# Attention of the even layer: six query/key buffers, side units paced over all steps, and an earlier start of the output projection

**Profiler page.** How to read it: one execution, slowest core, us unless ns; L and a number is a source line. 1 busy time by engine, 2 the same in 40 slices (tenths; PEclk the granted TensorE clock), 3 DMA queues, 4 the chain that set the end, 5 groups by cost and what they waited for, 6 DMA issues and landing times.

```text
span 2710.1 us, 46147 instructions; the slowest of 8 cores (2704.3 to 2710.1 us)
## 1 busy us (share of the span) xinstructions
PE 2594.3 (96%) x15779; PEld 1449.8 (53%) x15779; DVE 1228.2 (45%) x2266; ACT 767.1 (28%) x1457; POOL 249.7 (9%) x369
## 2 busy tenths in 40 slices
PE   6999999998898889999999999999999889999998
PEld 3555555554454445555555555555555545555554
DVE  4333243757666735334243532424476652423426
ACT  5110102334766653110102311010252451010013
POOL 2320210040001000000000000000001200000000
PEclk9999999998999999999999999999999989999999
DMA  6532314154214202221322213132272663132123
GB/s 157 91 56 45 64 33 76 53 54 80 32 37 80 51 32 41 42 48 24 51 36 35 36 32 53 19 51 47 64 192 66 162 114 59 17 63 36 24 32 126
DMA packets 120828, 163.31 MB, mean 60 GB/s; under 512 B 50624, under 2 KB 91488, under 8 KB 120096
## 3 DMA queue, kind: packets, MB, share of 16 engines
q0 software_dynamic: 49728, 90.14, 21.6%
q1 hardware_dynamic: 69728, 68.50, 8.7%
q10 hardware_dynamic: 1152, 1.70, 0.2%
HBM read 209.19 MB, written 39.52 MB: 92 GB/s over the span
## 4 chain that ended last, share of the span: by engine, by line
PE 86%; DVE 4%; DMA 3%; issue 3%; ACT 2%; SPq 1%; POOL 1%; DVEq 0%; ACTq 0%; POOLq 0%
PE ps L598 86%; DVE arena L1588 1%; DVE arena L1354 1%; DMA xT<-x_kept 1%; DMA kT<-arena 1%; DMA xT<-xT_in 0%; DMA vv<-arena 0%; SPq L2207 0%; ACT arena L1180 0%; DVE arena L1651 0%; POOL arena L1893 0%; DMA yd_phases<-arena 0%; DMA xT<-arena 0%; DMA yT<-arena 0%; ACT arena L1193 0%
## 5 line engine op out<-in xcount | busy, mean ns | idle before, releaser
L598 PE MATMUL ps<-arena,poolA 128*128 128x416 bf16 (+1 forms) x8480 | 1517.8, 339 | 19.1 <-DVE arena L1558 7.7
L598 PEld LDWEIGHTS ps<-arena,poolA 128*128 128x128 bf16 x8480 | 830.1, 98 | 680.1 <-issue 41.0
L598 PE MATMUL ps<-arena,poolB 128*128 128x416 bf16 (+2 forms) x4128 | 718.5, 333 | 9.7 <-DVE xT L1808 8.3
L1385 DVE TENSOR_TENSOR arena<-ps,arena 128x416 bf16<-128x416 f32 (+1 forms) x440 | 258.4, 588 | 932.4 <-PE ps L598 931.0
L1094 ACT ACTIVATE arena<-ps 128x416 bf16<-128x416 f32 (+1 forms) x440 | 226.0, 514 | 1405.0 <-PE ps L598 1394.7
L598 PEld LDWEIGHTS ps<-arena,poolB 128*128 128x128 bf16 x4128 | 394.9, 98 | 319.2 <-issue 16.4
L1402 DVE SCALAR_TENSOR_TENSOR xT<-ps,xT 128x416 f32<-128x416 f32 (+1 forms) x640 | 375.9, 588 | 205.9 <-PE ps L598 205.7
L598 PE MATMUL ps<-xT 128*128 128x128 bf16 (+4 forms) x848 | 199.5, 313 | 33.5 <-DVE arena L1588 10.3
L1588 DVE TENSOR_REDUCE arena<-ps 128x1 f32<-128x512 f32 (+2 forms) x320 | 174.8, 603 | 52.0 <-PE ps L598 50.4
L1354 DVE SCALAR_TENSOR_TENSOR arena<-xT,pv_sb,arena 128x416 bf16<-128x416 f32 (+3 forms) x280 | 173.7, 652 | 48.5 <-ACT arena L1071 46.1
L1925 POOL DMA_DIRECT2D poolA<-wgu x88 | 48.0, 547 | 1588.6 <-PE ps L598 1543.8
(11 more groups left out here) (155 smaller groups left out, 844.7 us busy)
## 6 DMA issues: line engine op xcount, KB each, us to landing
poolA<-wgu POOLq DMA_DIRECT2D x88, 512.0 KB, 5.7
poolB<-wd POOLq DMA_DIRECT2D x88, 256.0 KB, 9.8
xT<-xT_in SPq DMA_DIRECT2D x32, 208.0 KB, 12.9
yT<-arena SPq DMA_DIRECT2D x32, 208.0 KB, 2.0
toeplitz<-arena SPq DMA_DIRECT2D x32, 160.0 KB, 6.2
poolA<-ewa POOLq DMA_DIRECT2D x10, 512.0 KB, 7.6
xT<-toeplitz SPq DMA_DIRECT2D x4, 1280.0 KB, 19.5
x_kept<-xT SPq DMA_DIRECT2D x4, 1248.0 KB, 6.0
```

The costliest lines, as they stand in the source:

```text
L598: return pe.matmul(out, lhsT=lhsT, rhs=rhs, start=start, stop=stop, skip_group_check=True)
L1385: dve.tensor_tensor(out=hT[gi % 2][:, fl, t0:t0 + m], in0=PS[2 + b][:, :m], in1=sg[b][:, :m], op=ALU.mult).then_inc(*sig("h", "h", i, f, t))
```

**Timings so far.**

| what | value |
|---|---|
| time, median of 3 runs | 2716.49 us (lowest 2715.86) |
| the profiled execution: own time | 2711.66 us |
| its span, slowest core (core 2) | 2710.1 us |
| TensorE busy | 2594.3 us, 96% |
| VectorE busy | 1228.2 us, 45% |
| ScalarE busy | 767.1 us, 28% |
| GpSimd busy | 249.7 us, 9% |
| mean granted TensorE clock, 8 cores | 0.985 to 0.988 |
| the attention stage | about 600 to 980 us of the span |

**Reference program.**

```python
x += 0.5 * swiglu(rmsnorm(x))
z = rmsnorm(x) @ w_in                      # 1024 -> xa, gb, gc, q, k, v (512 each), fl (8)
logf = log_sigmoid(fl + b_f);  c = cumsum(logf)
s = q @ k.T * 64 ** -0.5 + c_q - c_k       # per head
s = where(key_pos <= query_pos, s, -inf)
yb = softmax(s) @ v
y = concat([ya, yb]) @ w_out               # ya: the gated short convolution
x += y
```

**Change tried.** There are six buffers of queries and keys, in chunks 2 to 7 of `xT` (`HELD` 2, `HOME`), so chunks 2 and 3 are saved and restored too. Side units are placed at fractional step numbers over all 360 steps (`paced`), the maxima of head h from step 45(h-2)+24 to 45(h-1)+24; projections and values are spread in the same way. The units before the first step are merged by position, with four projection units of pair 1 among them. The bank of the samples' output is skipped by the next four side units. Four of the 40 pieces of the output projection (`EARLY_OUT`: output chunks 0 to 3 of the first 416 columns) are placed into head 7. GpSimd clears the rows of six buffers, two of them before the remaining weights are asked for. The forget sums' DMAs of a head share one semaphore.

```diff
-HELD = 4
+HELD = 2
+HOME = [6, 7, 4, 5, 2, 3]
-NQ = 4
-MAIN = 28
+NQ = 6
+EARLY_OUT = 4
+def paced(units, first, last):
+    total = sum(cost(u) for u in units)
+    done = 0
+    out = []
+    for u in units:
+        out.append((first + (last - first) * done / total, u))
+        done += cost(u)
+    return out
+def first_units():
...
+    n = len(units)
+    at = [(i + 0.5, 2, u) for i, u in enumerate(units)]
+    at += [(n * (0.4 + 0.6 * (i + 0.5) / 13), 0, u) for i, u in enumerate(value_units(0)[:13])]
+    at += [(n * (0.6 + 0.4 * (i + 0.5) / 4), 1, u) for i, u in enumerate(proj_units(1)[:4])]
+    return [u for _, _, u in sorted(at, key=lambda x: x[:2])] + [("mtr", 0, 0, 0)] + value_units(0)[13:]
 def attn_order():
-    values = [("v", j, 0, 0) for j in range(17)]
-    order = mixed(first_pair(), values[:11]) + values[11:13] + [("mtr", 0, 0, 0)] + values[13:]
...
+    for h in range(1, 8):
+        first, last = (NSTEP * (h - 2) + 24 if h > 1 else 0), NSTEP * (h - 1) + 24
+        at += [(s, 0, u) for s, u in paced(max_units(h), first, last)]
+        at.append((last + 2, 0, ("mtr", h, 0, 0)))
+    at += [(s, 1, u) for s, u in paced(proj_units(1)[4:], 0, 20)]
+    at += [(s, 1, u) for s, u in paced(proj_units(2), 24, 98)]
+    at += [(s, 1, u) for s, u in paced(value_units(1), 100, 148)]
+    at += [(s, 1, u) for s, u in paced(proj_units(3), 130, 190)]
+    at += [(s, 1, u) for s, u in paced([("out", c, 0, 0) for c in range(EARLY_OUT)], 7 * NSTEP + 9, 8 * NSTEP - 2)]
 def with_banks(order):
+    samples_in, units_left = None, 0
...
+            if W_BANKS[n % 3] == samples_in and units_left > 0:
+                n += 1
             bank = W_BANKS[n % 3]
             n += 1
+            units_left -= 1
+            if kind == "pv":
+                samples_in, units_left = bank, 4
@@ TensorE, the walk over the order
-                            pe.wait_ge(*of("c in", i))
                             pe.wait_ge(*of("cs in", i))
...
+                    elif kind == "out":
+                        if i == 0:
+                            out_begins()
+                        out_chunk(i, j, wb)
@@ GpSimd
+            clear_rows(0)
+            clear_rows(1)
...
             load(n_aug, n_aug + 2)
+            clear_rows(2)
+            clear_rows(3)
+            pool.wait_ge(*of("aug1", 3, 1))
             pool.wait_ge(*of("acc", 3, 4, 2))
...
+            pool.wait_ge(*of("x put", 4, 1))
+            clear_rows(4)
+            clear_rows(5)
+            pool.wait_ge(*of("aug1", 5, 1))
             load(n_aug + 2, n_even)
@@ SyncE
-                sp.dma_start(out=xe_d[:, :, t0:t0 + n], in_=xT[:, HELD:DC, t0:t0 + n]).then_inc(*dsig("mv2_5", "x put", t))
+                sp.dma_start(out=xe_d[:, 2:6, t0:t0 + n], in_=xT[:, 4:DC, t0:t0 + n]).then_inc(*dsig("mv2_5", "x put", t, 0))
+            sp.dma_start(out=xe_d[:, 0:2, :], in_=xT[:, HELD:4, :]).then_inc(*dsig("mv1_2", "x put", 4, 1))
```

More of the change, by code:

```diff
@@ L108, in proj_units, with value_units @@
     return [(kind, p, t, 0) for t in range(5) for kind in ("pq", "pk")]
[L111 to L119, removed]
+def value_units(half):
+    return [("v", j, half, 0) for j in range(17)]
 def cost(unit):
@@ L126, in cost @@
         return 60 if k < j // 4 else 20 + 13 * (j % 4)
-    return {"pq": 140, "pk": 140, "v": 87, "p1s": 70, "p1n": 30, "mfin": 40, "mtr": 30}[kind]
-def spread(units, n):
+    return {"pq": 140, "pk": 140, "v": 87, "out": 140, "p1s": 70, "p1n": 10, "mfin": 30}[kind]
+def paced(units, first, last):
     total = sum(cost(u) for u in units)
-    runs = [[] for _ in range(n)]
     done = 0
+    out = []
     for u in units:
-        runs[min(n - 1, done * n // total)].append(u)
+        out.append((first + (last - first) * done / total, u))
@@ L137, in spread @@
         done += cost(u)
[L138 to L151, removed]
-    return out
[L155 to L175, removed]
@@ L178, in attn_order @@
-def attn_order():
-    values = [("v", j, 0, 0) for j in range(17)]
-    order = mixed(first_pair(), values[:11]) + values[11:13] + [("mtr", 0, 0, 0)] + values[13:]
[L182 to L192, removed]
+    return out
@@ new lines, in first_units @@
+def first_units():
+    rest = max_units(0)
+    units = []
+    for t, (t0, n) in enumerate(TT):
+        units += proj_units(0)[2 * t:2 * t + 2]
+        while rest[0][0] == "p1" and 128 * (rest[0][2] + 1) <= t0:
+            units.append(rest.pop(0))
+    units += rest
+    n = len(units)
[3 more added lines that the diff above has]
+    return [u for _, _, u in sorted(at, key=lambda x: x[:2])] + [("mtr", 0, 0, 0)] + value_units(0)[13:]
@@ new lines, in attn_order @@
+def attn_order():
+    at = []
+    for h in range(1, 8):
[7 more added lines that the diff above has]
+    at += [(s, 1, u) for s, u in paced([("out", c, 0, 0) for c in range(EARLY_OUT)], 7 * NSTEP + 9, 8 * NSTEP - 2)]
+    at.sort(key=lambda x: x[:2])
+    steps = [(h, s) for h in range(8) for s in range(NSTEP)]
+    order = first_units() + [("qk", 0, s, 0) for s in range(AHEAD)]
+    for n, (h, s) in enumerate(steps):
+        here = [u for place, _, u in at if n <= place < n + 1]
+        order += here[:1]
+        if n + AHEAD < len(steps):
+            order.append(("qk", *steps[n + AHEAD], 0))
+        order += here[1:] + [("pv", h, s, 0)]
@@ L199, in with_banks @@
     n = 0
+    samples_in, units_left = None, 0
     for kind, i, j, k in order:
         bank = None
-        if kind in ("pq", "pk", "p1", "p1s", "p1n", "mtr") or (kind == "v" and j == 1) or (kind == "pv" and STEPS[j][0] == 4):
+        if kind in ("pq", "pk", "p1", "p1s", "p1n", "mtr", "out") or (kind == "v" and j == 1) or (kind == "pv" and STEPS[j][0] == 4):
+            if W_BANKS[n % 3] == samples_in and units_left > 0:
+                n += 1
             bank = W_BANKS[n % 3]
             n += 1
+            units_left -= 1
+            if kind == "pv":
+                samples_in, units_left = bank, 4
         elif kind == "v":
@@ L430, in build_program @@
         qk_home = xT[:, HELD:DC, :].rearrange("p c n -> p (c n)").bitcast(BF16)
-        Qa = [qk_home[:, NT * 2 * k:NT * (2 * k + 1)] for k in range(NQ)]
-        Ka = [qk_home[:, NT * (2 * k + 1):NT * (2 * k + 2)] for k in range(NQ)]
+        Qa = [qk_home[:, NT * 2 * (c - HELD):NT * (2 * (c - HELD) + 1)] for c in HOME]
+        Ka = [qk_home[:, NT * (2 * (c - HELD) + 1):NT * (2 * (c - HELD) + 2)] for c in HOME]
         pT = [cv.bf16(512) for _ in range(4)]
@@ L675, in ffn, with out_begins @@
                         tail([1, 3, 4, 6][i], tile_fn, [lambda: conv_tile(0, 0), lambda: ffn_first(2), odd_first, None][i])
-            def even_out():
-                banks = (3, 7, 0, 1, 2, 4, 5)
-                srcs = [yaT[:, k, :] for k in range(4)] + [ybT[:, k, :] for k in range(4)]
+            def out_begins():
                 for name in [("ewoa", 0), ("ewoa", 1)] + [("ewo", k) for k in range(4, 8)]:
@@ L683, in even_out, with out_chunk @@
                 pe.wait_ge(*of("ya", 3, 4))
+                pe.wait_ge(*of("yb", 7, 0))
+            def out_chunk(c, t, b):
+                t0, n = TT[t]
+                srcs = [yaT[:, k, :] for k in range(4)] + [ybT[:, k, :] for k in range(4)]
+                take(b, ("pres", "yb", c, t))
+                for k in range(8):
+                    ins = mm(PS[b][:, :n], wB(("ewo", k))[:, c * 128:(c + 1) * 128], srcs[k][:, t0:t0 + n], k == 0, k == 7)
+                ins.then_inc(*sig(f"ps{b}", "py", "yb", c, t))
+            def even_out():
+                banks = (3, 7, 0, 1, 2, 4, 5)
                 def tile_fn(t):
-                    t0, n = TT[t]
                     pe.wait_ge(*of("yb", 7, t))
-                    for c in range(DC):
-                        b = banks[count["y"] % 7]
+                    for c in range(EARLY_OUT if t == 0 else 0, DC):
+                        out_chunk(c, t, banks[count["y"] % 7])
                         count["y"] += 1
[L691 to L694, removed]
                 tail(2, tile_fn, lambda: ffn_first(1))
@@ L1419, in ffn, with out_sum @@
                              [conv_first, lambda: ffn_first(2), None, None][i])
+            def out_sum(c, t):
+                t0, m = TT[t]
+                key = ("py", "yb", c, t)
+                b = int(T.get(key)[0][2]) if key in known else 4
+                dve.wait_ge(*of(*key))
+                if c >= HELD and t == 0:
+                    dve.wait_ge(*of("x get", c))
+                dve.tensor_tensor(out=xT[:, c, t0:t0 + m], in0=PS[b][:, :m], in1=xT[:, c, t0:t0 + m],
+                                  op=ALU.add).then_inc(*sig("res", "pres", "yb", c, t))
             def even_out():
                 def one(c, t):
[L1423 to L1430, removed]
+                    if t > 0 or c >= EARLY_OUT:
+                        out_sum(c, t)
                 tail(2, one, False, lambda: ffn_first(1))
@@ L1613, in even_attn @@
```

(42 more changed lines are left out.)

**After the run.** The kernel now needs 1.3% less time.

The changed kernel takes 2681.77 us (median; lowest 2680.26), the kernel before 2716.18 us on the same chip: a ratio of 0.9872, 95% interval 0.985 to 0.9895, or about 34 us less. Ratios and comparisons here use undisturbed executions alone. The profiled execution's span is 2681.1 us on its slowest core (core 7), and 2668.3 to 2681.1 over the cores.

A forecast was written before the change was run, and what follows sets the result against it. The prediction took TensorE to set the pace where the change acts, with about 49 us of waits between 600 and 1000 us. Terms of 12 + 3 + 3 + 5 + 4 = 27 us off 2716 gave 2689 us, range 2669 to 2714.

The forecast's parts named there:

- The turn around the samples' bank: Head changes, normalising on VectorE: skipping the bank that the samples' output occupies takes away 12 of 13.2 us of TensorE waits.
- The maxima's reductions: Waits on VectorE's row maxima, 11.4 us in 26, largely in the first head's preparation: spacing them out saves 3 us.
- The maxima's DMA: Row of query maxima coming by DMA, 5.1 us in three waits: starting it with some 16 steps of room saves 3 us.
- The output pieces in head 7: Last head, held up by exponentials: four output projection chunks of 1.57 us each fill about 5 us of idle TensorE.
- The clock: Attention stretches with granted clock 0.91 and 0.83: a steadier stream gives back 4 us, an estimate.
- The way to the slower side: Attention: GpSimd's extra clearing delays the first head, evenly spread maxima delay banks in every head; time ends at 2726 us.

**Why the prediction came out right, and what its sum had wrong.**

**The main cause** of the 34 us is that side units are spread evenly over the attention steps. With everything else of the change in place and only the units back in their old places (and no early output pieces), the kernel took 0.9942 of the time before; with the even places 0.987, about 20 us less. The rest came from skipping the bank of the samples' output (about 11 us when put alone into the kernel before) and perhaps from the six buffers (4 us, not clear of noise). Of the placing, the even rate of the row maxima is the larger part: packing each head's 40 reductions into 28 steps of 37 cost 15 us by the times and 14.9 us between two marks of the traces. Over the six heads concerned, the 28 crowded steps took 25 us more and the nine others only 10 us less; VectorE was busy for 79% of the former and 39% of the latter, where evenly placed it was at 78% and 79%. TensorE's waits on the maxima after the first head's preparation were 7.2 us packed and 0.8 evenly placed, so 6.4 of the 15 us show as such waits. How all of the rest comes about is not shown.

**The time.** Forecast 2689 us in 2669 to 2714, measured 2681.8; 27 us were expected and 34 came. The direction and the stage were right. The largest term of the sum, the bank of the samples' output, was not the main cause, and the even rate of the maxima, which was, stood there at 3 us. That the sum came near is in part luck: terms that were too large and too small made up for each other, as follows.

**The turn around the samples' bank, 12 us expected.** It was to come from waits (13.2 us in seven, of which 12 would go). Put alone into the kernel before, the skip gave about 11 us (ratio 0.9958, interval 0.9943 to 0.9973), but by another way: the waits fell only to 7.0 us, and the clock gave 5 us more (16.3 to 11.1 us lost to it). The prediction took the seven waits for seven changes of heads; the last, 1.7 us, is at the end of the eighth head, where the output projection begins, and it was still there after the change (1.6 us). With the units evenly placed, taking the skip away cost only 4.9 us between two marks of the traces, as the longest wait was then 1.6 us, not 2.7. So the term came out right only for the skip alone, and does not add to the placing.

**The maxima's reductions, 3 us expected.** This is the step that failed. The prediction put the 11.4 us of waits on them down largely to the preparation of the first head, and counted a quarter. About half of them (5.4 us, on the slowest core) lay there, and there the change gave about what was counted: the mark ahead of the first step came 3.0 us later with four projection units (6.3 us) more done. The other half came within the heads, nearly all of it in three of them (1.6 to 1.8 us each). All of them fell to 1.2 us, and what hung on the rate was more than the waits of the row: the 15 us above. A pace of work that changes is not priced by one wait's row.

**Values.** The second half of them is not in the sum at all. With their old groups put back, eight of them within 9 steps, TensorE waited up to 5.1 us on ScalarE's copy of them, and the clock was lower behind. ScalarE itself stood idle there, 6.23 us on one core, for the DMA that empties its staging buffers: what an even rate saves here is a wait on a transfer, not time of ScalarE. The old groups cost 5.4 us between the marks, though the times alone (0.9887 against 0.9872) do not separate the two.

**The maxima's DMA, 3 us expected.** Its waits (5.1 us in three) are gone; with the six buffers, the skip and the old places, 3.2 us of them were left. The prediction said 16 steps of room; it is 8, where it was 5. No run took this part alone.

**The output pieces in head 7, 5 us expected.** They gave 0.9 us between two marks, and nothing that the times show. Four pieces are 6.3 us of TensorE, but head 7 grew by 4.4 us and the rest behind it shrank by 5.3. The waits on the exponentials there fell only from 6.1 to 4.8 us. A piece of eight matmuls (1.57 us) is longer than any one wait (at most 1.36 us), so most of it delays the next scores. This is how the numbers are read here; no run tried shorter pieces.

**The clock, 4 us expected.** The granted clock between 596 and 984 us fell short of full by 16.3 us in the mean of the cores before and by 3.2 us after: 13 us came back, beside 18 us of idle time. This term was too small by three times; 5 us of it came with the skip alone, and 6 us with the even places (8.8 to 2.6 us). The falls in the rows read follow waits: in the kernel before, one of 0.81 and one of 2.34 us were followed by a granted clock of 0.50, and the eight matmuls behind took 2.93 us in place of 1.57. The Trainium skill, in "TensorE: Matmul & The Clock Gate", section "A second HAM failure mode: psum-queue depth-cycling", states that frequent small idle times between groups of matmuls make the gate fall and rise again, and that throughput drops by it; this trace agrees, with clocks of 0.50 behind such waits. In this stage idle time and clock came back together, 31 us of both for 18 us of idle time.

**The way to the slower side.** GpSimd's extra clearing was feared to hold up the first head, and evenly spread maxima to delay banks in every head. GpSimd was busy 16.10 of 20 us as attention began, up from 9.70. The kernel with the same clearing and the old places had the mark ahead of the first step at 640.9 us, where the kernel before had it at 643.0, so the clearing held up nothing that can be seen. The maxima did the opposite of what was feared: evenly spread, they are the larger part of the gain.

**What was given back.** The stage and what follows it were 36 us ahead at a mark in the odd layer, the end 32 us. TensorE's waits on residual chunks that come back by DMA grew from 15.2 to 17.8 us in the mean of the cores. Why was not tried. The prediction took nothing off its sum for such waits, and widened its range for them instead.

**What to carry to other kernels.**

Where several engines take turns at the same steps, try an even rate of side work over all steps: here the steps crowded with one engine's work lost 25 us and the thin ones gave back 10, and the waits in the profile showed only some of it. When an engine's copy is named as what TensorE waited for, look at what that engine itself waited for. Look for the unit that is packed most tightly, not for the wait that is longest. A step that is to fill "idle" time wants a look at how long the single waits are: here each was shorter than the step, and the step gained next to nothing.

**What the runs showed of the hardware that was not expected.**

The clock fell on short waits. In the kernel before, TensorE waited 0.81 and 2.34 us at the first change of heads, and from 696 to 700 us the granted clock was 0.50, that is 1.2 GHz; no wait on the samples' bank in the whole stage was longer than 2.7 us. Not every such wait brought it down: one of 1.28 us at the second change of heads did so on no core. In the changed kernel with the plain turn of banks, the six waits at changes of heads (0.9 to 1.5 us) left the clock at 1.00 on every core, and the seventh, 1.56 us at the end of the eighth head, had 0.50 beside it on six of the eight cores.

The start of attention has a wait that the change made longer: the copy of projected keys on VectorE waits for the DMA that writes the keys out, and TensorE for the copy. From 590 to 640 us TensorE's waits on that copy are 1.5 us in the mean of the cores before and 5.1 after. With the six buffers and the old places they are 0.5 us, so they go with the new order of units ahead of the first step; no run changed that order alone. All waits of TensorE in that stretch fell all the same, from 10.7 to 7.5 us. In the changed kernel on core 7, VectorE's waits from 596 to 612 us, and TensorE's wait behind them:

```profile
DVE arena L1570 <- DMA kT<-arena: 6.0, 1, 6.0
```

```profile
608.38 0.24 PE L583 MATMUL ps<-ident_b,maskneg 128*128 128x128 bf16 x1 [4.07 <-DVE arena L1570]
```

From 600 to 620 us the mean granted clock is 0.91 before and after.
